# A pipelined head, moved decays and states that stay loaded in a hybrid decoder step

### Which function is being tuned?

```python
def mixer_layer(x, attend, conv_buf, ssm0, pre_g, post_g, w_in_l, ...):
    h = rmsnorm(x, pre_g)                                    # x: 520 x 2048
    (qa, ka, va, qi, ki, wi, za, qkv_b, a_b, b_b, zb, ga, gb) = split_proj(jnp.einsum('btd,dn->btn', h, w_in_l))
    ...
    o_a = attend(qa, ka, va, qi, wi, ki)                     # top-256 of an indexer, then attention
    y_a = jnp.einsum('btc,cd->btd', o_a * jax.nn.silu(za), w_pa_l)
    conv_out, new_buf = causal_conv(qkv_b, conv_buf, conv_w_l)
    ...
    g = -jnp.exp(a_log_l.astype(f32)) * jax.nn.softplus(a_b.astype(f32) + dt_bias_l.astype(f32))   # decays
    beta = jax.nn.sigmoid(b_b.astype(f32))
    o_b, ssm_new = gated_delta_chunked(qb, kb, vb, g, beta, ssm0)
    o_b = rmsnorm(o_b, gdn_g).astype(x.dtype).reshape(B, T, B_WIDTH)     # output norms, per head of 128
    y_b = jnp.einsum('btc,cd->btd', o_b * jax.nn.silu(zb), w_pb_l)
    merged = jax.nn.sigmoid(ga) * y_a + jax.nn.sigmoid(gb) * y_b
    out = jnp.einsum('btd,de->bte', merged, w_o_l)
    x = x + rmsnorm(out, post_g)
# for a sample, T = 1, the delta rule is one update of an (8 heads x 128 x 128) state per sample:
#   S <- S * exp(g) + k (v - S^T k exp(g)) beta,  out = S^T q
```

### What does the change do?

The head works block by block: x is scaled with the norm's weight along the free axis, converted 512 columns at a time, and two projections are begun by halves of the tokens; the a/b product follows the third projection. The decays are computed during the threshold search. In the sparse attention six weight tiles are converted in quarters. The 64 sample states are loaded once, through GpSimd's queue during the delta rule, into the places of the keys and values of branch B; they are updated inside the merge, one group of four at each tile, and stored from there. The gating of the attention heads is done inside the delta rule, and the output norms of the eight heads are taken as one batch, the samples' apart. The diff, cut to its core:

```diff
-            for t in range(TT):
-                sp.dma_start(x_nat[:, t, :], x_prompt[0, tok(t), :]).then_inc(x_in[t], 16)
-            sp.dma_start(x_nat[0:NS, TT, :], x_sample.rearrange("b s d -> (b s) d")).then_inc(x_in[TT], 16)
-            sp.dma_start(wa[:, :, 0:80], w_in_v[:, :, C_KI:C_KI + 80]).then_inc(wa_in, 16)
-            sp.dma_start(wa[:, :, 80:96], w_in_v[:, :, C_AB:C_AB + 16], ).then_inc(wa_in, 16)
-            sp.dma_start(st_nat, state_conv[0].rearrange("b j c -> (b j) c")).then_inc(st_in, 16)
-            sp.dma_start(conv_s[0, :, 0:2, :], state_conv[0, :, 1:3, :]).then_inc(cv_out, 16)
+            sp.dma_start(x_nat[:, 0, :], x_prompt[0, tok(0), :]).then_inc(blk_in[0], 16)
+            sp.dma_start(pre_b, pre_norm[0:1, :].broadcast_to([P, D])).then_inc(pre_in, 16)
+            for t in range(1, TT):
+                sp.dma_start(x_nat[:, t, :], x_prompt[0, tok(t), :]).then_inc(blk_in[t], 16)
+            sp.dma_start(x_nat[0:NS, TT, :], x_sample.rearrange("b s d -> (b s) d")).then_inc(blk_in[TT], 16)
...
+            sp.dma_start(wa[:, :, 0:80], w_in_v[:, :, C_KI:C_KI + 80]).then_inc(wa_in, 16)
+            sp.dma_start(wa[:, :, 80:96], w_in_v[:, :, C_AB:C_AB + 16], ).then_inc(wa_in, 16)
+            sp.dma_start(st_nat, state_conv[0].rearrange("b j c -> (b j) c")).then_inc(st_in, 16)
+            sp.dma_start(conv_s[0, :, 0:2, :], state_conv[0, :, 1:3, :]).then_inc(cv_out, 16)
...
+            def load_S(h):
+                for q in (h, h + BH):
+                    g.dma_start(UB[:, U_BK + q, 0:NP].rearrange("p (r n) -> p r n", r=4),
+                                state_ssm[0, 4 * (q % 2):4 * (q % 2) + 4, q // 2].rearrange("b k v -> k b v")).then_inc(S_in, 16)
             for h in range(BH):
                 pool.wait_ge(g_exp, h + 1)
                 if h:
@@ -495,13 +504,22 @@
                 pool.wait_ge(g_msk, 2 * h + 1)
                 g.affine_select(out=Di, in_=Di, compare_op=ALU.is_ge, fill=0.0, base=0,
                                 pattern=[[0, TT], [-1, P]], channel_multiplier=1).then_inc(g_msk, 1)
-
+                if h:
+                    load_S(h - 1)
...
+            def x_T(t):
+                n = TOK[t]
+                pe.wait_ge(x_scaled, t + 1)
+                for q in range(4):
+                    if t and (t < TT or q == 0):
+                        pe.wait_ge(xT_sb, 4 * t + q - 3)
+                    for u in range(4):
+                        k = 4 * q + u
+                        dst = mb[q][:, u * P:u * P + P] if t < TT else mb[0][:, k * NS:k * NS + NS]
+                        m = te.transpose(dst, x_nat[0:n, t, k * P:k * P + P], ident[0:n, 0:n])
+                    if t < TT or q == 3:
                         m.then_inc(parT_ps, 1)
-                if t:
-                    pe.wait_ge(xT_sb, 4 * t + 1)
-                    ab_tile(t - 1)
+
+            def project_half(pair, slot, half):
+                for k in range(KT):
+                    for ws, xs in ((0, 0), (0, 1), (1, 0)):
+                        m = te.matmul(pj[pair][:, half, 0:HALF], wsp[:, slot, ws, k, :],
+                                      hT[:, k, xs, half * HALF:half * HALF + HALF],
+                                      start=(k == 0 and ws + xs == 0), stop=(k == KT - 1 and ws == 1))
+                if half:
+                    m.then_inc(proj_done, 1)
+            for t in range(3):
+                x_T(t)
+            pe.wait_ge(w_lo, 1)
+            pe.wait_ge(xT_sb, 12)
+            project_half(0, 0, 0)
+            x_T(3)
+            pe.wait_ge(w_lo, 2)
+            project_half(1, 1, 0)
+            x_T(4)
+            pe.wait_ge(xT_sb, 17)
+            project_half(0, 0, 1)
+            project_half(1, 1, 1)
...
+            tiles_b(0, (2,))
+            pe.wait_ge(wa_lo, 1)
+            for t in range(5):
+                ab_tile(t)
+            tiles_b(0, (3,))
...
+            pe.wait_ge(dec_v, 1)
+            te.matmul(mb[2][:, 0:32], tri_le[:, :], gv[:, 0, 0:32], start=True, stop=True)
+            te.matmul(mb[2][:, 32:64], ones[:, :], gv[:, 0, 0:32], start=True, stop=True).then_inc(dec_ps, 1)
+            with pe.Fori(2, 8) as i:
+                tiles_c(i)
...
+            zb_part(8)
             pe.wait_ge(s_bc, 1)
             te.matmul(mb[0][:, 0:64], ones[0:NS, :], gsm[0:NS, 2, :], start=True, stop=True)
             te.matmul(mb[0][:, 64:128], ones[0:NS, :], gsm[0:NS, 3, :], start=True, stop=True)
             te.matmul(mb[0][:, 128:192], ones[:, :], gsm[:, 4, :], start=True, stop=True).then_inc(s_bcs, 1)
-            zb_part(8)
+            sums_ps = [mb[2][:, :], mb[3][:, :], pj[0][:, 0, :], pj[0][:, 1, :]]
+            for h in range(BH):
+                pe.wait_ge(nq_sq, 17 + h)
+                if h >= 4:
+                    pe.wait_ge(nq_rt, 32 + h - 3)
+                te.matmul(sums_ps[h % 4], ones[:, :], nrm_g[h], start=True, stop=True).then_inc(nq_ps, 1)
+                zb_part(1)
+            pe.wait_ge(S_in, 16 * 16)
             for q in range(16):
-                pe.wait_ge(S_in[q % 4], 16 * (q // 4 + 1))
                 for r in range(4):
                     e = 4 * q + r
-                    m = te.matmul(mb[1][:, 2 * e:2 * e + 2], Sld[q % 4][:, r, :], kqs[:, e, :], start=True, stop=True)
+                    m = te.matmul(mb[1][:, 2 * e:2 * e + 2], UB[:, U_BK + q, r * P:r * P + P], kqs[:, e, :], start=True, stop=True)
                 m.then_inc(s_ks, 1)
-                zb_part(1)
-            pe.wait_ge(s_vn, 1)
+                zb_part(0 if q < 2 or q >= 14 else 2 if q < 6 else 1)
+            zb_part(8)
+            pe.wait_ge(s_sq, 1)
+            te.matmul(mb[0][:, 192:256], ones[:, :], gsm[:, 4, :], start=True, stop=True).then_inc(s_nps, 1)
+            pe.wait_ge(nq_rt, 40)
             te.transpose(mb[2][0:64, 0:P], gsm[:, 5, :], ident[:, :])
             te.transpose(mb[2][0:64, P:2 * P], gsm[:, 6, :], ident[:, :]).then_inc(s_tps, 1)
             zb_part(8)
-            pe.wait_ge(s_tsb, 2)
-            for q in range(16):
-                pe.wait_ge(s_vx, q + 1)
-                if q >= 2:
-                    pe.wait_ge(s_new, q - 1)
-                te.matmul(mb[2 + q % 2][:, :], kns, vexp[q % 2].rearrange("p r n -> p (r n)"),
-                          start=True, stop=True).then_inc(s_op, 1)
-                if 4 <= q < 12:
-                    zb_part(4)
-
-            pe.wait_ge(s_new, 16)
+            zb_part(16)
+
+            def rank1(i, j, first):
+                pe.wait_ge(s_vx, 4 * i + (j + 1))
+                if not (first and j < 2):
+                    pe.wait_ge(s_new, 4 * i + (j - 1))
+                te.matmul(mb[2 + j % 2][:, :], kns, vexp[j % 2].rearrange("p r n -> p (r n)"), start=True, stop=True).then_inc(s_op, 1)
+
+
             pe.wait_ge(w_lo, G_E + 1)
             pe.wait_ge(proj_evac, G_E)
             pe.wait_ge(gated, 8)
-            for n in range(16, 24):
-                head_sums(n)
-                project_step(1, 0, UA16, n - 16, 0, 8)
-            pe.wait_ge(nq_rt, nq_ln(23))
-            for k in range(8):
-                pe.wait_ge(gated, 9 + k)
-                project_step(0, 0, UBq16, k, 8, 8)
+            project(1, 0, UA16, 0, 8)
+            rank1(0, 0, True)
+            pe.wait_ge(gated, 17)
+            project(0, 0, UBq16, 8, 8)


             def merge(i, first):
                 for j in range(4):
-                    before = not (first and j == 0)
-                    if before:
+                    if not (first and j == 0):
                         pe.wait_ge(w_lo, 4 * i + (G_E + j + 1))
                         pe.wait_ge(y_evac, 8 * i + (2 * j - 1))
                         project(1, j % 2, UA16, 0, 8)
+                        rank1(i, j, first)
                         pe.wait_ge(y_evac, 8 * i + 2 * j)
                         project(0, j % 2, UBq16, 8, 8)
...
+            def root(t):
+                act.wait_ge(mean_sq, t + 1)
+                sc.activation(rs_x[:, t:t + 1], rs_x[:, t:t + 1], ACT.Sqrt).then_inc(rms, 1)
...
+            square(0)
+            root(0)
+            square(1)
+            root(1)
+            square(2)
+            x_top(0)
+            root(2)
+            square(3)
+            x_top(1)
+            hi(0, 16, None)
+            x_top(2)
+            root(3)
+            square(4)
+            root(4)
+            hi(1, 16, None)
+            x_top(3)
+            x_top(4)
...
+            def hi_quarter(slot, arrived, freed, q):
+
+                if q == 0:
+                    act.wait_ge(w_in_s[slot], arrived)
+                    act.wait_ge(proj_done, freed)
+                ks = slice(4 * q, 4 * q + 4)
+                m = sc.activation(wsp[:, slot, 0, ks, :].rearrange("p k n -> p (k n)"), raw[:, slot, ks, :].rearrange("p k n -> p (k n)"),
+                                  ACT.Copy, scale=W_SC)
+                if q < 3:
+                    m.then_inc(w_hi_q, 1)
+                else:
```

(191 more changed lines are left out.)

266 lines of the change are left out of this document (110 added, 156 removed).

### What does the profiler show before the change?

One profiled execution on the slowest core, in us unless ns is written; L12 is line 12 of the kernel. 1 busy time (PEld: TensorE's weight loads), 2 busy tenths in 40 slices (PEclk: granted clock), 3 DMA queues, 4 the chain that ended last, 5 costly groups with the idle time before them and its releaser, 6 DMA issues.

```text
span 1986.7 us, 37098 instructions
## 1 busy us (share of the span) xinstructions
PE 1821.5 (92%) x15484; PEld 1544.0 (78%) x15484; DVE 896.4 (45%) x1725; ACT 603.2 (30%) x1014; POOL 233.0 (12%) x290
## 2 busy tenths in 40 slices
PE   3999989999999999789878999999989779999996
PEld 2888876988888888677666888888877458888885
DVE  4422135224577778855212444444433564552224
ACT  6212235221222232244355222222212333222232
POOL 7570003700000000020310000000002100000000
PEclk8999999999999999899889999999999889999998
DMA  6353341422433333221312122222225435553343
GB/s 211 98 145 88 106 109 44 128 75 76 106 86 105 95 95 102 68 75 54 103 49 64 38 67 60 57 57 69 61 76 159 117 90 145 158 139 108 101 120 140
DMA packets 306629, 190.98 MB, mean 96 GB/s; under 512 B 12639, under 2 KB 293472, under 8 KB 304802
## 3 DMA queue, kind: packets, MB, share of 16 engines
q1 hardware_dynamic: 267046, 153.72, 28.3%
q10 hardware_dynamic: 33588, 23.14, 3.7%
q0 software_dynamic: 5888, 12.60, 2.1%
HBM read 170.59 MB, written 19.03 MB: 95 GB/s over the span
## 4 chain that ended last, share of the span: by engine, by line
PE 80%; DVE 10%; ACT 5%; issue 2%; SPq 1%; DMA 1%; ACTq 0%; DVEq 0%; POOL 0%
PE pj L544 63%; PE mb L838 2%; PE mb L831 2%; DVE wsp L1294 2%; PE pj L641 1%; DVE idx L1379 1%; ACT wsp L986 1%; PE pj L788 1%; PE mb L847 1%; DVE hT L1317 1%; PE pj L723 1%; PE mb L705 1%; PE mb L901 1%; PE mb L889 1%; SPq L318 1%
## 5 line engine op out<-in xcount | busy, mean ns | idle before, releaser
L544 PE MATMUL pj<-hT,wsp 128*128 128x260 f16 x8832 | 1066.9, 276 | 7.1 <-ACT kIT L1009 3.1
L544 PEld LDWEIGHTS pj<-hT,wsp 128*128 128x128 f16 x8832 | 864.0, 99 | 161.5 <-issue 25.8
L1294 DVE SCALAR_TENSOR_TENSOR wsp<-raw,wsp 128x2048 f16<-128x2048 f32 x124 | 284.1, 2291 | 242.9 <-ACT wsp L986 240.5
L544 PE MATMUL pj<-UB,wsp 128*128 128x260 f16 x2304 | 266.3, 275 | 9.0 <-DVE UB L1753 5.8
L986 ACT ACTIVATE wsp<-raw 128x2048 f16<-128x2048 f32 x124 | 236.1, 1904 | 121.6 <-DMA raw<-in_w_pb_dram 95.7
L544 PEld LDWEIGHTS pj<-UB,wsp 128*128 128x128 f16 x2304 | 224.1, 97 | 46.6 <-DVE UB L1753 7.3
L452 POOL DMA_INDIRECT UB<-in_cache_kidx_dram,off_i x128 | 146.3, 1143 | 236.7 <-PE mb L631 179.3
L544 PE MATMUL pj<-UA,wsp 128*128 128x260 f16 x768 | 93.1, 280 | 4.0 <-DVE idx L1783 4.0
L544 PEld LDWEIGHTS pj<-UA,wsp 128*128 128x128 f16 x768 | 76.0, 99 | 18.7 <-issue 5.1
L1009 ACT ACTIVATE UA<-pj 128x520 f32 (+1 forms) x28 | 16.8, 601 | 220.1 <-PE pj L544 197.8
L1685 DVE COPY UA<-mb 128x512 f32<-128x512 f32 x48 | 33.2, 692 | 102.8 <-PE mb L838 102.8
(11 more groups left out here) (394 smaller groups left out, 1767.7 us busy)
## 6 DMA issues: line engine op xcount, KB each, us to landing
raw<-in_w_in_dram SPq DMA_DIRECT2D x92, 1024.0 KB
raw<-in_w_o_dram SPq DMA_DIRECT2D x16, 1024.0 KB
idx<-in_state_ssm_dram ACTq DMA_DIRECT2D x32, 256.0 KB, 2.9
raw<-in_w_pa_dram SPq DMA_DIRECT2D x16, 512.0 KB
raw<-in_w_pb_dram SPq DMA_DIRECT2D x16, 512.0 KB
gates<-kIT ACTq DMA_DIRECT2D x16, 260.0 KB, 2.0
idx<-gates SPq DMA_DIRECT2D x16, 260.0 KB, 2.9
UA<-in_x_prompt_dram SPq DMA_DIRECT2D x4, 1024.0 KB, 10.6
```

The lines of the kernel that those rows point to most:

```text
L544: m = te.matmul(pj[pair][:, half, 0:HALF], wsp[:, slot, ws, k0 + k, :], rhs[:, k, xs, half * HALF:half * HALF + HALF], start=(k == 0 and w ...
L1294: ve.scalar_tensor_tensor(out=wsp[:, slot, 1, :, :].rearrange("p k n -> p (k n)"), in0=raw[:, slot, :, :].rearrange("p k n -> p (k n)"), s ...
```

### How long did it take before?

| | |
|---|---|
| measured, median of 3 runs | 1991.07 us (1988.66 to 1992.65) |
| span of the profiled execution | 1986.7 us |
| TensorE busy | 1821.5 us, 92% |
| VectorE busy | 896.4 us, 45% |
| ScalarE busy | 603.2 us, 30% |
| GpSimd busy | 233.0 us, 12% |
| projections from the normed x (line 544, 8832 matmuls) | 1066.9 us |
| projections of the gated heads and of the merged output (2304 and 768) | 266.3 us and 93.1 us |

### What did the forecast say?

TensorE was taken to bound the kernel. From 1991 us, head 12, decays 6, quarters 1 and states 25 us came off and 2 us of delta-rule waits were added: 1949 us, 8 times in 10 between 1930 and 1968 us.

### Faster or slower?

The edit saved 2.7% of the run time.

The changed kernel takes 1938.01 us (median of 4, 1930.16 to 1939.21), the kernel before 1989.89 us (median of 4, 1988.66 to 1992.65): 51.9 us less, a ratio of 0.9729 with a 95% interval of 0.9701 to 0.9757. The profiled executions span 1986.7 us and 1936.2 us, 50.5 us apart. TensorE's busy time over the whole span hardly changed (1821.5 us and 1823.8 us), so in the total what went is standstill (the span less the busy time): 165.2 us before, 112.4 us after.

The account below looks back on a forecast made before the run.

Parts of the forecast that it names:

- The frame: Whole kernel: TensorE, busy 1821.5 of 1986.7 us, loses no matrix product; only its standstill or low-clock time can be won.
- The total: Whole kernel: 1991 us less 12, 6, 1 and 25 us, plus 2 us, giving 1949 us; 0.95 chance of faster.
- The states: From 1450 us into the merge: one load, updates hidden in the merge; 25 of about 35 us won back.
- the head: Kernel start: weights asked for first, half projections from about 30 us, a/b product after the projections; 12 us less.
- decays: TensorE's one 4.7 us wait for the decays and the chain of table loads behind it go; 6 us less.
- quarters: Conversions done in quarters: about 1 us less.
- the longer waits in the delta rule: Delta rule, where the attention heads' gating is fitted between VectorE's steps: waits grow, costing 2 us.
- the second read of the states: Stage of the sample states: their second load goes; part of the 25 us expected there, no size of its own.
- The eight norms share their function tables: Stage of the sample states: the eight norms share function tables; part of the 25 us there, no size of its own.
- The other side: Merge: updated states leave late, 16 tiles each wait 3 us, 48 us eat the gain, about 1997 us; slower 0.03.

### Why was the prediction right, and which term was too small?

The main cause: in the stage of the sample states TensorE had been left waiting on chains of ScalarE and VectorE, for the most part after its filler products (parts of projections that wait for nothing there) had run out, and now the same chains run under those products. From the end of the delta rule to the output's first transposes it takes 290.1 us in place of 333.9 us, 43.8 us of the 50.5 us between the two traces. The kernel before with this part alone changed took 1950.78 us, 40.3 us less. The same stage took 290.1 to 293.8 us in all five traces that have it as changed.

- **The frame: TensorE bounds, only its standstill and its low clock can be won.** Right. Its busy time is 1821.5 us before and 1823.8 us after, while the span fell by 50.5 us.
- **The total, 42 us less expected, 50.5 us between the traces.** The sum came closer than its terms. The states brought 18.8 us more than their 25 us; the head brought 5.3 us less than its 12 us, decays and quarters together 0.8 us less than 7 us, the longer waits in the delta rule cost 1.1 us less than 2 us, and the stretch of the indexer and the threshold search, in no term, took 5.3 us longer (482.3 us, then 487.6 us). That stretch differs as much between executions with the same code there: with only the states, gating and norms changed it took 487.1 us. That the errors went both ways is luck.
- **The head, 12 us expected.** Too much. The first half projection was put at 30 us and came at 33.08 us. TensorE stands still 9.2 us less before the indexer's first product (43.75 us, then 34.51 us), but is busy 2.5 us more (the 48 matmuls of the first half projection take 7.87 us, those of the second 5.48 us), and the same work is reached 6.7 us earlier; over all traces, three with the old head and five with the new one, 6.7 to 9.0 us earlier. With the old head put back the kernel took 1941.44 us, only 3.4 us more, within the spread of the runs (1939.1 to 1946.94 us against 1930.16 to 1939.21 us). That the clock behind the head takes its gain back, a theory formed on the first trace, fell: the next stretch took 482.3 to 489.1 us behind the old head and 483.9 to 487.6 us behind the new one.
- **The decays, 6 us, and the quarters, 1 us.** The sum was nearly right (7.8 us gained, 1.6 us given back in the l2 norms, 6.2 us left). With the decays put back alone the kernel took 1942.2 us, 4.2 us more, and TensorE again waited 4.7 us for them. By TensorE's standstill from the threshold search's last count to the first norm sum the decays are worth 6.1 to 6.6 us (25.0 us with them put back, 18.3 to 18.9 us in the five traces with both changes) and the quarters 2.3 us (27.2 and 27.3 us in the two traces with neither). The first comes near the 6 us, though behind it the l2 norms take 1.1 to 1.8 us more, at a granted clock of 0.86 for 0.92; the second is twice what was expected, on one trace.
- **The states, "of about 35 us I expect 25 us back".** The mechanism was right, this term was mis-sized: it brought 43.8 us. The waits alone fell from 39.4 us (11.5 + 6.8 + 5.9 + 5.8 + 4.0 + 3.1 + 1.4 + 0.9) to 5.7 us, 33.7 us less, where I had left 10 of 35 us standing. The other 10.1 us, 43.8 less 33.7, I had not counted. They are busy time, 294.2 us before and 284.4 us after. The 2124 projection matmuls, the same in both, take 258.0 us and 251.5 us, the rank-one products 19.8 us and 18.0 us: together 8.3 us less at unchanged shapes, where the granted clock of the stage was 0.93 and then 0.98. The sums of the norms take 11.7 us and 8.1 us, but there the shape changed too (260 columns at a time, then 512, without the samples), and the products of states with keys and queries take 1.6 us more. The other four traces with the changed stage show 284.6 to 287.8 us busy, so the gain in busy time is 6.5 to 9.9 us. Before, the granted clock from 1575 to 1600 us is 0.73 (the third number from the end); after, from 1550 to 1600 us it is 1.00. 1.00 stands for 2.4 GHz and 0.50 for 1.2 GHz, and a mean between them is a mix of both.

```profile
1575.00:1600.00 25.00, 16.80 (x70) 11.45 (x70) 10.01 (x16) 16.82 (x26) 0.00 (x0) 0.73 0.00 1
```

- **Which piece of it.** With sums, norms and gating moved behind the fillers the kernel took 1955.02 us, 17.0 us more than the changed kernel; with the updates done ahead of the merge 1949.73 us, 11.7 us more. A filler part of 5.5 us now runs where TensorE waited 5.9 us for the broadcast of the decays. These are each undone alone and need not add up; the broadcast, and the gating of the attention heads inside the delta rule, were not tried by themselves. For the gating the trace of before has a sign: VectorE did it between the updates, and TensorE waited 6.8 us for them.
- **That the second read of the states would count.** The prediction named it among the states' gains without a price of its own. It is worth nothing: with 4.2 MB read again the kernel took 1933.03 us, no more than without, and in the kernel before VectorE waited once for such a load, 2.9 us, while TensorE worked on without a stop.
- **"The eight norms share their function tables".** This step missed. One batch of eight has two table loads where two batches of four had four, but the samples' norms, now apart, have two of their own: four before, four after. So no load is saved; what was won comes from where the chain of the norms runs.
- **Longer waits in the delta rule, 2 us.** 0.9 us by the traces (378.0 us before, 378.9 us after): VectorE waits 92.4 us for the squarings, it was 102.8 us, so the gating fitted into waits that it had.
- **The other side, stores that leave too late, 1997 us.** It did not happen. From the second tile of the merge to the output it takes 188.8 us before (1619.6 to 1808.4) and 204.7 us after (1553.25 to 1757.9): 15.9 us more, just the 15 rank-one products that moved there, at 1.05 us each. VectorE waited for a store twice, 1.7 us in all, and TensorE never.

The Trainium skill's page "TensorE: Matmul & The Clock Gate", Part 1, says that the low clock is the default state and activity releases it. Around the 13.53 us wait in the run with the norms behind the fillers this agrees, with a granted clock of 0.59 from 1548 to 1573 us. The last section has a stretch in which the clock falls without standstill.

The Trainium skill's page "ScalarE: Activation LUTs", section "Table sets: the hidden batching unit", says that ln followed by exp needs one load, as one set has both. Here the measurement decides otherwise: between the logarithms and the exponentials of the norms ScalarE loads a table each time, before and after the change. Before (ScalarE's timeline; the second batch has its loads at 1592.93 and 1602.28 us):

```profile
1579.07 1.28 ACT L1164 ACT_TABLE_LOAD   x1
1580.37 0.69 ACT L1164 ACTIVATE idx<-pj,small 128x520 f32<-128x520 f32 x1
...
1587.29 1.28 ACT L1168 ACT_TABLE_LOAD   x1
1588.59 1.69 ACT L1168 ACTIVATE idx<-idx 128x520 f32<-128x520 f32 x3
```

After, the batch of eight and the samples' batch:

```profile
1476.98 1.28 ACT L1299 ACT_TABLE_LOAD   x1
...
1491.46 1.28 ACT L1303 ACT_TABLE_LOAD   x1
...
1519.66 1.28 ACT L1311 ACT_TABLE_LOAD   x1
...
1523.73 1.28 ACT L1312 ACT_TABLE_LOAD   x1
```

### What carries over to other kernels?

When the bounding engine waits, look first at the order of its independent work, not at the amount: the filler products belong ahead of and between the chains of the other engines, and short steps that need a turn of three engines belong one by one into a long loop that has room. Price such a move by the wait plus what runs at the lower clock behind it; here that was 33.7 us, and 6.5 to 9.9 us of busy time. A transfer that nothing waits for was worth nothing when it was removed. To say what a small change is worth, compare the bounding engine's standstill in its stretch: that repeated within 0.6 us between traces, where the time of the stretch differed by 4 us.

### What did the runs show of the hardware that was not expected?

The stretch of the indexer and the threshold search, from its first indexer product to the last count, is nearly the same work in all eight traces. It took 482.3 us before and 487.6 us after; the changed kernel took 489.1 us there with the old head, 487.6 us with the norms and gating behind the fillers, 487.5 us with the updates ahead of the merge, 483.9 us with the decays put back and 484.3 us with the states read twice, and the kernel before with only the states, gating and norms changed took 487.1 us. The standstill of TensorE in it is 10.3 to 10.5 us in all eight; its busy time is what differs, 471.8 to 478.8 us. The sparse attention behind it is the same code in five of them and took 194.5 to 198.5 us, with 18.3 to 18.9 us of standstill. In one place of the first stretch the granted clock falls although TensorE does not stand still. Busy time by stretch of the kernel after, and its timeline of the same place:

```profile
440.00:445.00 5.00, 5.00 (x44) 4.85 (x42) 0.00 (x0) 0.00 (x0) 0.00 (x0) 0.92 0.74 200
445.00:450.00 5.00, 5.00 (x24) 4.53 (x24) 2.33 (x6) 0.00 (x0) 0.00 (x0) 0.50 0.02 3
450.00:455.00 5.00, 5.00 (x28) 3.60 (x26) 1.26 (x8) 0.00 (x0) 0.00 (x0) 0.56 0.00 0
455.00:460.00 5.00, 5.00 (x48) 4.36 (x46) 0.45 (x1) 2.55 (x3) 0.00 (x0) 1.00 0.14 53
```

```profile
441.17 4.12 PE L676 MATMUL pj<-qblk,UB 128*128 128x32 f32 x32
445.22 3.59 PE L687 MATMUL pj<-qblk,kIT 64*128 64x16 f32 x16
448.74 8.27 PE L578 MATMUL pj<-hT,wsp 128*128 128x260 f16 x48
```

It falls during a run of matmuls of 32 and 16 columns, and the 48 matmuls behind them take 8.27 us where they take 5.5 us at full clock. Before, the same place shows 0.50 for one stretch of 5 us:

```profile
445.00:450.00 5.00, 5.00 (x40) 4.96 (x39) 1.38 (x2) 0.00 (x0) 0.00 (x0) 0.85 0.70 191
450.00:455.00 5.00, 5.00 (x25) 3.86 (x25) 1.72 (x9) 0.00 (x0) 0.00 (x0) 0.50 0.02 3
455.00:460.00 5.00, 5.00 (x46) 4.32 (x45) 0.00 (x0) 1.15 (x2) 0.00 (x0) 0.97 0.00 0
```

So TensorE can be on the lower clock in a stretch that the trace counts as fully busy, and from execution to execution the stretch of the indexer and the threshold search alone differs by up to 6.8 us. That is as large as the head's or the decays' share, which is why neither could be told apart well by whole times. Why one execution gets more of it than another stays open.
